# A fourth split buffer for some weight chunks of a hybrid decoder step, with the low parts moved one place forward

## The chip, the cores and the metric

The kernel runs on all 8 cores of one Trainium2 chip. Each core computes 128 of the 1024 prompt positions and one of the 8 sample sequences (4 positions), so 132 columns in all, and each core reads all weights. The time is that of the slowest core, in microseconds (us).

## The reference, cut to what matters

One layer of a decoder. Here `x` is the residual stream, `n(.)` an RMS norm, `mem` 256 memory tokens.

```python
h = x + W_out[ window_attention(n1) ; gated_groupnorm(retention(n1)) ],  n1 = n(x), projected by W_in
q = n(h) @ w_xq                    # 4 heads of 256
mk, mv = n(mem) @ w_xk, n(mem) @ w_xv
h = h + softmax(q @ mk.T / 16) @ mv @ w_xo
h = h + square(relu(n(h) @ w_up)) @ w_down
y = n(h)
```

Besides `y`, the keys, values and retention states are returned. Everything is float32.

## The kernel before, in words

**Chunks.** Every weight matrix is cut into chunks of 1024 rows by 256 columns, 1 MB each, held as 128 partitions x 8 blocks x 256. `CHUNKS` lists them in the order of use: the input projection, `mk0..3`, `mv0..2`, `out0..3` (W_out), `xq0..3`, `mv3`, `xo0..3`, `up0..15`, and the 16 `dn` chunks. SyncE's queue loads them into a ring of raw buffers (`HOME`), each as soon as the low part of the buffer's last chunk has been made.

**The split.** All but the `dn` chunks are multiplied in two parts. ScalarE copies the raw chunk, rounded, into `whi` (`hi(name)`, line 503, the copy at line 501). VectorE subtracts that from the raw chunk and leaves the rest, in bfloat16, in `wlo` (`lo(name)`, line 1184, the subtraction at line 1189). TensorE then runs 16 matmuls on the high part (`hi_product`, line 744) and 16 on the low part (`lo_product`, line 754); `own(name)` is both, and adds one to `unit_done`. Chunk number w lies in split buffer w % 3, so `hi(name)` waits until TensorE is done with the chunk three places earlier.

**The banks.** A unit's sums go to one of two pairs of PSUM banks, in turn. `begin(name)` makes TensorE wait until the unit two places earlier has been read out of its pair. For `out` and `xo` units that is VectorE's `added(name, n, j)` (lines 1433 and 1436), two additions into the residual stream; for `up` units it is `up_sum` (line 1531); for `xq` units `summed` (line 1212).

**From the residual stream to the next product.** After `added` of part j, ScalarE's `residual_pieces(j, ...)` (lines 640 to 646) makes two rounded copies for the high parts `a_hl` and two bfloat16 copies `a_bf`. VectorE's `residual_lo(j, ...)` (line 1443) waits for the first two and makes the low parts of `a_hl`. GpSimd squares the two new blocks (`squared`, lines 454 and 457) for the norm. `first_two` (line 1063) runs `xq0` and `xq1` (later `up0` and `up1`) on the first six blocks, then the norm's sum, then the last two blocks.

**Order.** There is no scheduler: every engine works through its own list, as written, and an instruction that waits holds up all behind it on that engine. Counts on semaphores tie the lists together; `w_hi` and `w_lo` count chunks, so the parts are made in the order of `SPLIT` on each engine. The stretch that the change touches runs from `out0` to the first `up` chunks. `sc` (scores of window and cross attention, 8 KB per partition) and `pT` (transposed probabilities) are scratch of the attention stages.

The cross attention's output is taken by `cross_piece(i)` (ScalarE, line 669) and `cross_lo(i)`, `sample_lo(i)` (VectorE, line 1476 on, subtraction at line 1194) into `b_hl` and `b_bf`, on which `xo0..3` run.

Of the kernel before, what the change touches and what calls it, by code (L numbers as in the profile page):

```python
# [183 lines left out]
def layer(nc, io):  # L184
    with ExitStack() as ctx:
        top = [(nc.sbuf_base + 31) // 32 * 32]

        def place(name, shape, dt=F32, at=None):
            size = int(np.prod(shape[1:])) * (2 if dt == BF16 else 4)
            if at is None:  # L190
                at = top[0]
                top[0] = at + (size + 31) // 32 * 32
            return nc.alloc_sbuf_tensor_at(name, shape, dt, offset=at), at
# [303 lines left out]
        def _(act):  # L497
            st = Steps(act, S("act_steps"))

            def copy(out, in_, scale=1.0):  # L500
                return act.activation(out, in_, ACT.Copy, scale=scale)  # L501

            def hi(name):

                c = C[name]
                act.wait_ge(*raw_ready(c))
                w = W[name]
                if w >= N_SPLIT:
                    act.wait_ge(S("unit_done"), USED[SPLIT[w - N_SPLIT]])
                copy(whi[:, w % N_SPLIT], raw_of(c)).then_inc(S("w_hi"), 1)  # L510

            def piece(hi_out, bf_out, src):

                copy(hi_out, src).then_inc(S("x_hi"), 1)
                copy(bf_out, src).then_inc(S("x_hi"), 1)
# [168 lines left out]
            act.wait_ge(S("sx_turned"), 1)  # L684
            copy(sxpT[:].rearrange("p a t -> p (a t)"), ps[:, 1, 0:2 * P]).then_inc(S("sx_pT"), 1)
            hi("xo2")
            for i in range(2):
                cross_piece(i)
                act.wait_ge(S("sx_out"), i + 1)
                piece(b_hl[:, 4 * i:4 * i + 4, 0, P:T], b_bf[:, 4 * i:4 * i + 4, P:T], sample_sums(i))  # L690
            hi("xo3")
            residual_pieces(0, 1, G_MLP)
            hi("up0")
            residual_pieces(1, 1, G_MLP)
            residual_pieces(2, 1, G_MLP)
            hi("up1")
            residual_pieces(3, 1, G_MLP)
            hi("up2")
            warm(ACT.Sqrt)
            root(5, rstd[:], ps[:, 7, 0:T], 1.0 / D, eps_n, newton[0])  # L700
            act.wait_ge(S("mem_stored"), 32)
# [6 lines left out]
                act.activation(hid[:, 2 * j:2 * j + 2, :], tmp[:, b], ACT.Square).then_inc(S("hidden"), 1)  # L708

            for j in range(16):  # L710
                if j + 3 < 16:
                    hi(f"up{j + 3}")
                hidden(j)
            warm(ACT.Sqrt)
            act.wait_ge(S("residual"), 24)
# [4 lines left out]
        def _(pe):  # L720
# [15 lines left out]

            def hi_product(name, chunk, hl, k0=0, first=True, ready=None, blocks=range(KB)):

                s, b, w = W[chunk] % N_SPLIT, bank_pair(name), 2 * hl.shape[-1]
                for m in range(2):  # L740
                    for k in blocks:
                        if ready is not None and m == 0:
                            ready(k)
                        pe.matmul(ps[:, b + m, 0:w], whi[:, s, k, m * P:(m + 1) * P], hl[:, k0 + k].rearrange("p a t -> p (a t)"),  # L744
                                  start=first and k == 0, stop=False, skip_group_check=True)

            def lo_product(name, chunk, bf, k0=0, last=True, blocks=range(KB)):

                s, b, w = W[chunk] % N_SPLIT, bank_pair(name), bf.shape[-1]
                if blocks[0] == 0:  # L750
                    lo_there(chunk)
                for m in range(2):
                    for k in blocks:
                        mm = pe.matmul(ps[:, b + m, 0:w], wlo[:, s, k, m * P:(m + 1) * P], bf[:, k0 + k, :],  # L754
                                       start=False, stop=last and k == KB - 1, skip_group_check=True)
                if blocks[-1] == KB - 1:
                    mm.then_inc(S("unit_done"), 1)
# [177 lines left out]
            def mem_keys(j, m):  # L935

                name = f"mk{j}"
                if m == 0:
                    begin(name, name)
                else:  # L940
                    lo_there(name)
                s, b = W[name] % N_SPLIT, bank_pair(name) + m
                for k in range(KB):
                    w = whi[:, s, k, m * P:(m + 1) * P]
                    pe.matmul(ps[:, b, 0:NM], w, mhi[:, k, :], start=k == 0, stop=False)  # L945
                    pe.matmul(ps[:, b, 0:NM], w, mlo[:, k, :], start=False, stop=False)  # L946
                lo_there(name)
                for k in range(KB):
                    mm = pe.matmul(ps[:, b, 0:NM], wlo[:, s, k, m * P:(m + 1) * P], mbf[:, k, :], start=False, stop=k == KB - 1)  # L949
                if m == 1:  # L950
                    mm.then_inc(S("unit_done"), 1)

            def mem_half(j, m):

                name = f"mv{j}"
                if m == 0:
                    begin(name, name)
                s, b, c = W[name] % N_SPLIT, bank_pair(name) + m, slice(m * P, (m + 1) * P)
                for k in range(KB):
                    pe.matmul(ps[:, b, 0:CW], mhi[:, k, c], whi[:, s, k, :], start=k == 0, stop=False)  # L960
                    pe.matmul(ps[:, b, 0:CW], mlo[:, k, c], whi[:, s, k, :], start=False, stop=False)  # L961
                lo_there(name)
                for k in range(KB):
                    mm = pe.matmul(ps[:, b, 0:CW], mbf[:, k, c], wlo[:, s, k, :], start=False, stop=k == KB - 1)
                if m == 1:
                    mm.then_inc(S("unit_done"), 1)

# [213 lines left out]
        def _(dve):  # L1181
            st = Steps(dve, S("dve_steps"))

            def lo(name):

                c = C[name]
                w = W[name]
                dve.wait_ge(S("w_hi"), w + 1)
                dve.tensor_tensor(wlo[:, w % N_SPLIT], raw_of(c), whi[:, w % N_SPLIT].bitcast(F32), ALU.subtract).then_inc(S("w_lo"), 1)  # L1189

            def piece_lo(name, out, src, hi_part, in_psum=False):

# [286 lines left out]
            def sample_lo(i):  # L1479
                piece_lo(f"so{i}", b_hl[:, 4 * i:4 * i + 4, 1, P:T], sample_sums(i), b_hl[:, 4 * i:4 * i + 4, 0, P:T], True)  # L1480
# [170 lines left out]
```

## Time and profile before

| | us |
|---|---|
| three runs | 344.09, 345.93, 364.89 (median 345.93) |
| the profiled execution's own time | 345.14 |
| its span on the slowest core (core 2) | 343.4 |
| spans of the eight cores | 337.4 to 343.4 |
| busy in that span: TensorE matmul, VectorE, ScalarE, GpSimd | 321.5, 219.0, 158.7, 30.2 |

The span is from the first to the last instruction of core 2; 1.74 us of the execution lie outside it. Times in rows are counted from the span's start on the core that the group names, core 2 if none. A row of the timeline says: start, duration, engine, source line, operation, output <- inputs, shape, count, and in brackets how long the engine sat idle before it and what ended that. Several instructions can stand merged in a row. Engines: PE is TensorE, DVE VectorE, ACT ScalarE, POOL GpSimd.

### The profile page before, as it was taken

How to read it: one execution, taken by the hardware profiler on the slowest of the kernel's cores; microseconds unless marked ns; L12 is line 12 of the kernel's file. 1: busy time of each engine (PE TensorE's matmuls, PEld its weight loads, DVE VectorE, ACT ScalarE, POOL GpSimd, SP SyncE). 2: the span in 40 equal slices, each digit the busy share in tenths (PEclk: the TensorE clock that was granted, in tenths of full speed). 3: DMA queues.
4: the chain of work that ended last, by engine and by line, in shares of the span. 5: the costliest groups of instructions: out<-in, count | busy, mean ns of one | idle time of the engine just before them, and what ended most of it. 6: DMA issues, size and time to landing. Idle time of an engine off the chain costs nothing.

```text
span 343.4 us, 6405 instructions; the slowest of 8 cores (337.4 to 343.4 us)
## 1 busy us (share of the span) xinstructions
PE 321.5 (94%) x2748; PEld 297.5 (87%) x2748; DVE 219.0 (64%) x299; ACT 158.7 (46%) x231; POOL 30.2 (9%) x36
## 2 busy tenths in 40 slices
PE   7899999599999999999988999987899999999991
PEld 6789988499789899989978799987899999999991
DVE  1545979983689743589999995789999810010104
ACT  1347645082534623553769354878899620000001
POOL 0000006600000000002240000310000000120200
PEclk9999999879999999999999999999999999999997
DMA  6999999960333695313987739999999998883001
GB/s 97 339 290 324 345 388 284 314 224 2 122 124 122 180 318 181 141 42 84 288 287 240 253 122 280 318 324 342 340 334 335 336 351 293 312 257 123 0 2 63
DMA packets 13788, 78.30 MB, mean 228 GB/s; under 512 B 1784, under 2 KB 2304, under 8 KB 5824
## 3 DMA queue, kind: packets, MB, share of 16 engines
q1 hardware_dynamic: 13312, 77.21, 69.2%
q0 software_dynamic: 304, 0.66, 0.6%
q8 instruction: 22, 0.36, 0.4%
q10 hardware_dynamic: 144, 0.03, 0.1%
q14 instruction: 6, 0.05, 0.0%
HBM read 76.69 MB, written 1.33 MB: 227 GB/s over the span
## 4 chain that ended last, share of the span: by engine, by line
PE 67%; DVE 25%; issue 3%; DMA 3%; ACT 1%; SPq 0%; DVEq 0%
PE ps L1174 17%; PE ps L744 15%; DVE wlo L1189 9%; PE ps L754 7%; PE ps L820 6%; PE ps L828 6%; DMA krg<-w_in 3%; PE ps L945 3%; PE ps L946 2%; PE ps L949 2%; DVE a_hl L1443 2%; PE ps L778 1%; PE ps L1115 1%; PE ps L930 1%; DVE small L1293 1%
## 5 line engine op out<-in xcount | busy, mean ns | idle before, releaser
L1189 DVE TENSOR_TENSOR wlo<-raw,whi 128x2048 bf16<-128x2048 f32 x44 | 100.5, 2287 | 6.4 <-ACT whi L501 6.1
L501 ACT ACTIVATE whi<-raw 128x2048 fp32r<-128x2048 f32 (+1 forms) x45 | 84.0, 1871 | 32.6 <-PE ps L754 12.9
L744 PE MATMUL ps<-a_hl,whi 128*128 128x264 f32 x448 | 64.5, 296 | 7.1 <-DVE sc L1279 3.9
L744 PEld LDWEIGHTS ps<-a_hl,whi 128*128 128x128 f32 x448 | 58.2, 193 | 8.8 <-issue 8.4
L1174 PE MATMUL ps<-hid,raw 128*128 128x132 f32 x512 | 57.8, 276 | 0.0
L1174 PEld LDWEIGHTS ps<-hid,raw 128*128 128x128 f32 x512 | 57.7, 190 | 0.0
L1538 DVE TENSOR_TENSOR tmp<-ps,rstd 128x264 f32<-128x264 f32 x4 | 1.7, 432 | 54.2 <-PE ps L1174 54.2
L754 PE MATMUL ps<-a_bf,wlo 128*128 128x132 bf16 x448 | 32.3, 224 | 1.9 <-DVE wlo L1189 1.9
L754 PEld LDWEIGHTS ps<-a_bf,wlo 128*128 128x128 bf16 x448 | 27.0, 99 | 3.9 <-issue 2.3
L716 ACT ACTIVATE sq<-x 128x264 f32<-128x264 f32 x1 | 0.4, 422 | 56.9 <-DVE x L1540 56.9
L820 PE MATMUL ps<-krg,pri_xt 128*128 128x256 f32 x112 | 25.7, 382 | 0.1
L828 PE MATMUL ps<-pri_kw,pri_x 128*128 128x256 f32 x112 | 25.5, 382 | 0.0
L820 PEld LDWEIGHTS ps<-krg,pri_xt 128*128 128x128 f32 x112 | 20.8, 190 | 3.9 <-issue 0.7
L828 PEld LDWEIGHTS ps<-pri_kw,pri_x 128*128 128x128 f32 x112 | 21.0, 192 | 2.6
L454 POOL TENSOR_TENSOR sq<-x 128x264 f32<-128x264 f32 x11 | 9.1, 827 | 123.3 <-DVE x L1540 90.3
L744 PE MATMUL ps<-b_hl,whi 128*128 128x264 f32 x128 | 17.7, 289 | 0.7 <-DVE x L1436 0.6
L744 PEld LDWEIGHTS ps<-b_hl,whi 128*128 128x128 f32 x128 | 16.1, 188 | 1.0 <-issue 1.0
L945 PE MATMUL ps<-mhi,whi 128*128 128x256 f32 x64 | 16.4, 294 | 0.0
L960 PE MATMUL ps<-whi,mhi 128*128 128x256 f32 x64 | 16.2, 293 | 0.0
L946 PE MATMUL ps<-mlo,whi 128*128 128x256 f32 x64 | 15.5, 281 | 0.0
L961 PE MATMUL ps<-whi,mlo 128*128 128x256 f32 x64 | 15.3, 279 | 0.0
L1531 DVE TENSOR_REDUCE tmp<-ps 128x264 f32<-128x528 f32 x16 | 11.1, 702 | 3.2 <-PE ps L754 3.2
(237 smaller groups left out, 428.9 us busy)
## 6 DMA issues: line engine op xcount, KB each, us to landing
raw<-w_up SPq DMA_DIRECT2D x16, 1024.0 KB, 11.3
raw<-w_dn SPq DMA_DIRECT2D x16, 1024.0 KB, 9.6
raw<-w_in SPq DMA_DIRECT2D x7, 1024.0 KB, 10.1
raw<-w_mk SPq DMA_DIRECT2D x4, 1024.0 KB, 10.7
raw<-w_mv SPq DMA_DIRECT2D x4, 1024.0 KB, 6.2
raw<-w_out SPq DMA_DIRECT2D x4, 1024.0 KB, 6.1
raw<-w_xq SPq DMA_DIRECT2D x4, 1024.0 KB, 8.4
raw<-w_xo SPq DMA_DIRECT2D x4, 1024.0 KB, 6.2
```

The costliest lines, as they stand in the source:

```text
L501: return act.activation(out, in_, ACT.Copy, scale=scale)
L744: pe.matmul(ps[:, b + m, 0:w], whi[:, s, k, m * P:(m + 1) * P], hl[:, k0 + k].rearrange("p a t -> p (a t)"), start=first and k == 0, stop= ...
L754: mm = pe.matmul(ps[:, b + m, 0:w], wlo[:, s, k, m * P:(m + 1) * P], bf[:, k0 + k, :], start=False, stop=last and k == KB - 1, skip_group_ ...
L820: mm = pe.matmul(ps[:, bank_pair(f"pk{n}"), 0:RH * RQ], pri_xt[n % 3][:, k, :], krg[:, k, :], start=k == 0, stop=k == KB - 1)
L828: mm = pe.matmul(ps[:, 4 + f // 2, f % 2 * 2 * P:(f % 2 + 1) * 2 * P], pri_x[n % 4][:, f * P:(f + 1) * P], pri_kw[n % 2][:], start=n == 0 ...
L945: pe.matmul(ps[:, b, 0:NM], w, mhi[:, k, :], start=k == 0, stop=False)
L946: pe.matmul(ps[:, b, 0:NM], w, mlo[:, k, :], start=False, stop=False)
L960: pe.matmul(ps[:, b, 0:CW], mhi[:, k, c], whi[:, s, k, :], start=k == 0, stop=False)
L961: pe.matmul(ps[:, b, 0:CW], mlo[:, k, c], whi[:, s, k, :], start=False, stop=False)
L1174: mm = pe.matmul(ps[:, b + i, 0:T], w[:, k, i * P:(i + 1) * P], hid[:, g * KB + k, :], start=g == 0 and k == 0, stop=g == 3 and k == KB - ...
L1189: dve.tensor_tensor(wlo[:, w % N_SPLIT], raw_of(c), whi[:, w % N_SPLIT].bitcast(F32), ALU.subtract).then_inc(S("w_lo"), 1)
L1531: dve.tensor_reduce(tmp[:, b], halves(pair(name, 2 * T)), AX.X, ALU.add).then_inc(S("up_summed"), 1)
```

## The change

A fourth pair of split buffers is laid over scratch of the attention stages: `whi_3` over `sc`, `wlo_3` over the first half of `pT`. A table says which chunk uses which buffer: up to `mv2` and `out0` it is the old cycle of three; `out1`, `xq1`, `xo3` and each fourth `up` chunk (3, 7, 11, 15) use the fourth; and the others are dealt anew over the first three. `hi` now waits for the chunk that last used the same buffer. ScalarE makes `xo3`'s and the first `up` chunks' high parts one place earlier, VectorE makes the low parts of `out3` to `up2` one place earlier. Where the scratch is still needed, a wait is added: for `state_added` ahead of `out1`'s high part, for `cross_turned` ahead of `xo3`'s, for `cross_out` ahead of `xo3`'s low part.

```diff
+    at = {n: i % 3 for i, n in enumerate(SPLIT[:W["out1"]])}
+    at |= {"out1": 3, "out2": 1, "out3": 2, "xq0": 0, "xq1": 3, "xq2": 1, "xq3": 2, "mv3": 0, "xo0": 1, "xo1": 2, "xo2": 0, "xo3": 3}
+    at |= {f"up{j}": (1, 2, 0, 3)[j % 4] for j in range(16)}
...
+        whi_3, _ = place("whi_3", [P, KB, CW], F32R, at=at_sc)
+        wlo_3, _ = place("wlo_3", [P, KB, CW], BF16, at=at_pT)
...
-                w = W[name]
-                if w >= N_SPLIT:
-                    act.wait_ge(S("unit_done"), USED[SPLIT[w - N_SPLIT]])
-                copy(whi[:, w % N_SPLIT], raw_of(c)).then_inc(S("w_hi"), 1)
+                for b in before_in_split(name)[-1:]:
+                    act.wait_ge(S("unit_done"), USED[b])
+                copy(split_hi(name), raw_of(c)).then_inc(S("w_hi"), 1)
...
+            act.wait_ge(S("state_added"), 1)
             piece(b_hl[:, 4:8, 0, :], b_bf[:, 4:8, :], zmix[:, 4:8, :])
...
             hi("xo2")
+            act.wait_ge(S("cross_turned"), 2)
+            hi("xo3")
             for i in range(2):
                 cross_piece(i)
                 act.wait_ge(S("sx_out"), i + 1)
                 piece(b_hl[:, 4 * i:4 * i + 4, 0, P:T], b_bf[:, 4 * i:4 * i + 4, P:T], sample_sums(i))
-            hi("xo3")
+            hi("up0")
             residual_pieces(0, 1, G_MLP)
-            hi("up0")
             residual_pieces(1, 1, G_MLP)
+            hi("up1")
             residual_pieces(2, 1, G_MLP)
-            hi("up1")
+            hi("up2")
             residual_pieces(3, 1, G_MLP)
-            hi("up2")
...
             for j in range(16):
-                if j + 3 < 16:
-                    hi(f"up{j + 3}")
+                if j == 0:
+                    hi("up3")
+                if j + 4 < 16:
+                    hi(f"up{j + 4}")
                 hidden(j)
...
             lo("out2")
+            lo("out3")
...
             added("out0", 0, 0)
-            lo("out3")
             residual_lo(0, G_X, "x")
+            lo("xq0")
             added("out1", 0, 1)
+            residual_lo(1, G_X, "x")
             added("out2", 0, 2)
-            residual_lo(1, G_X, "x")
             residual_lo(2, G_X, "x")
-            lo("xq0")
+            lo("xq1")
             added("out3", 0, 3)
             residual_lo(3, G_X, "x")
-            lo("xq1")
             summed("xq0", xq[:, 0:2, :])
...
             sample_lo(1)
+            dve.wait_ge(S("cross_out"), 2)
+            lo("xo3")
             added("xo0", 1, 0)
-            lo("xo3")
+            lo("up0")
             residual_lo(0, G_MLP, "u")
             added("xo1", 1, 1)
             added("xo2", 1, 2)
             residual_lo(1, G_MLP, "u")
             residual_lo(2, G_MLP, "u")
-            lo("up0")
+            lo("up1")
             added("xo3", 1, 3)
             residual_lo(3, G_MLP, "u")
-            lo("up1")
             lo("up2")
```

VectorE's list from the additions of `out0` to those of `out3`, before. `wlo` rows are low parts (here of `out3` and `xq0`), `x_53` rows the additions of `added`, `a_hl` rows `residual_lo`.

```order
L1433 TENSOR_TENSOR x_53<-ps,x_53 128x264 [waits unit_done,silu]
L1436 TENSOR_TENSOR x_53<-ps,x_53 128x264 [waits residual]
L1189 TENSOR_TENSOR wlo<-raw,whi 128x2048 [waits w_hi,residual]
L1443 SCALAR_TENSOR_TENSOR a_hl<-x_53,par,a_hl 128x132 [waits x_hi]
L1443 SCALAR_TENSOR_TENSOR a_hl<-x_53,par,a_hl 128x132
L1433 TENSOR_TENSOR x_53<-ps,x_53 128x264 [waits unit_done]
L1436 TENSOR_TENSOR x_53<-ps,x_53 128x264 [waits residual]
L1433 TENSOR_TENSOR x_53<-ps,x_53 128x264 [waits unit_done,residual]
```

The same place after the change; the line numbers are 27 or 28 higher.

```order
L1216 TENSOR_TENSOR wlo<-raw,whi 128x2048 [waits w_hi] x2
L1461 TENSOR_TENSOR x_53<-ps,x_53 128x264 [waits unit_done,silu]
L1464 TENSOR_TENSOR x_53<-ps,x_53 128x264 [waits residual]
L1471 SCALAR_TENSOR_TENSOR a_hl<-x_53,par,a_hl 128x132 [waits x_hi,residual]
L1471 SCALAR_TENSOR_TENSOR a_hl<-x_53,par,a_hl 128x132
L1216 TENSOR_TENSOR wlo<-raw,whi 128x2048 [waits w_hi]
L1461 TENSOR_TENSOR x_53<-ps,x_53 128x264 [waits unit_done]
L1464 TENSOR_TENSOR x_53<-ps,x_53 128x264 [waits residual]
L1471 SCALAR_TENSOR_TENSOR a_hl<-x_53,par,a_hl 128x132 [waits x_hi,residual]
```

`out3`'s low part has moved from behind the additions of `out0` to ahead of them (the second of the `x2`), and `xq0`'s from behind those of `out2` to ahead of those of `out1`. In the same way `xq1`'s now stands ahead of the additions of `out3`. ScalarE's list has not changed in this stretch.

ScalarE's list at the pieces of the `xo` stage, before. `whi` rows are high parts (`xo3`, `up0`, `up1`), `a_hl` and `a_bf` rows `residual_pieces`.

```order
L501 ACTIVATE whi<-raw 128x2048
L501 ACTIVATE a_hl<-x_53,par 128x132 x2
L501 ACTIVATE a_bf<-x_53,par 128x132 x2
L501 ACTIVATE whi<-raw_121 128x2048
L501 ACTIVATE a_hl<-x_53,par 128x132 x2
L501 ACTIVATE a_bf<-x_53,par 128x132 x2
L501 ACTIVATE a_hl<-x_53,par 128x132 x2
```

After the change, from the high part of `up0` on.

```order
L526 ACTIVATE whi<-raw_123 128x2048
L526 ACTIVATE a_hl<-x_53,par 128x132 x2
L526 ACTIVATE a_bf<-x_53,par 128x132 x2
L526 ACTIVATE a_hl<-x_53,par 128x132 x2
L526 ACTIVATE a_bf<-x_53,par 128x132 x2
L526 ACTIVATE whi<-raw_124 128x2048
L526 ACTIVATE a_hl<-x_53,par 128x132 x2
```

`up0` (`raw_123`) has taken the place of `xo3`, which went ahead of the cross attention's pieces, and `up1` (`raw_124`) now stands between the pieces of parts 1 and 2.

## Rows read from the trace of the kernel before

**Rows 1.** Chain of waits: start us, us, what; two pieces of it
```profile
204.72 2.02 PE ps L1115 x16
...
277.21 57.67 PE ps L1174 x512
```

**Rows 2.** Timeline of PE, out1's end to the first cross scores
```profile
169.75 2.18 PE L744 MATMUL ps<-b_hl,whi 128*128 128x264 f32 x16
...
173.52 2.18 PE L744 MATMUL ps<-b_hl,whi 128*128 128x264 f32 x16 [0.63 <-DVE x L1436]
...
179.15 0.86 PE L754 MATMUL ps<-a_bf,wlo 128*128 128x132 bf16 x12 [0.96 <-DVE wlo L1189]
179.96 1.70 PE L744 MATMUL ps<-a_hl,whi 128*128 128x264 f32 x12
...
182.88 0.41 PE L754 MATMUL ps<-a_bf,wlo 128*128 128x132 bf16 x4
...
188.69 2.22 PE L1092 MATMUL ps<-mkT,xq 128*128 128x256 f32 x8 [0.97 <-DVE xq L1217]
```

**Rows 3.** Timeline of DVE, out and xq stage
```profile
168.90 0.43 DVE L1436 TENSOR_TENSOR x<-ps,x 128x264 f32<-128x264 f32 x1
169.37 2.29 DVE L1189 TENSOR_TENSOR wlo<-raw,whi 128x2048 bf16<-128x2048 f32 x1
171.58 0.99 DVE L1443 SCALAR_TENSOR_TENSOR a_hl<-x,par,a_hl 128x132 fp32r<-128x132 f32 x2
...
179.38 0.43 DVE L1436 TENSOR_TENSOR x<-ps,x 128x264 f32<-128x264 f32 x1
...
183.39 0.70 DVE L1212 TENSOR_REDUCE xq<-ps 128x264 f32<-128x528 f32 x1
...
188.20 0.43 DVE L1217 TENSOR_TENSOR xq<-xq,rstd 128x264 f32<-128x264 f32 x1
```

**Rows 4.** Timeline of ACT, pieces of part 0 and xq0's high part
```profile
169.37 0.70 ACT L501 ACTIVATE a_hl<-x,par 128x132 fp32r<-128x132 f32 x2 [0.34 <-DVE x L1436]
...
170.57 1.90 ACT L501 ACTIVATE whi<-raw 128x2048 fp32r<-128x2048 f32 x1
```

**Rows 5.** Timeline of POOL, out stage
```profile
169.42 2.72 POOL L454 TENSOR_TENSOR sq<-x 128x264 f32<-128x264 f32 x1 [9.83 <-DVE x L1436]
173.45 0.63 POOL L454 TENSOR_TENSOR sq<-x 128x264 f32<-128x264 f32 x1 [1.31 <-DVE x L1436]
```

**Rows 6.** Line 1443 alone: ns min/median/max, first and last start, forms
```profile
L1443 DVE SCALAR_TENSOR_TENSOR a_hl<-x,par,a_hl x16: 343/356/906, 171.6 to 228.4; 128x132 fp32r<-128x132 f32 x16
```

**Rows 7.** Timeline of DVE, xo stage and first up chunks
```profile
208.14 0.69 DVE L1194 TENSOR_TENSOR b_hl<-ps,b_hl 128x512 fp32r<-128x512 f32 x1 [1.36 <-ACT b_bf L501]
...
226.83 0.43 DVE L1436 TENSOR_TENSOR x<-ps,x 128x264 f32<-128x264 f32 x1
...
234.28 0.97 DVE L1200 RECIPROCAL rstd<-rstd 128x132 f32<-128x132 f32 x1
```

**Rows 8.** Timeline of PE, xo stage and first up chunks
```profile
211.86 1.23 PE L744 MATMUL ps<-b_hl,whi 128*128 128x264 f32 x8
...
227.41 1.71 PE L744 MATMUL ps<-a_hl,whi 128*128 128x264 f32 x12
...
233.90 2.17 PE L744 MATMUL ps<-a_hl,whi 128*128 128x264 f32 x16 [1.65 <-DVE tmp L1531]
...
241.61 2.19 PE L744 MATMUL ps<-a_hl,whi 128*128 128x264 f32 x16 [1.65 <-DVE tmp L1531]
```

**Rows 9.** Timeline of PE, window and retention stage, core 6
```profile
54.65 3.72 PE L828 MATMUL ps<-pri_kw,pri_x 128*128 128x256 f32 x16 [0.32 <-DVE pri_kw L1271]
...
68.12 5.41 PE L828 MATMUL ps<-pri_kw,pri_x 128*128 128x256 f32 x16 [2.12 <-DVE pri_kw L1271]
```

**Rows 10.** Timeline of PE, core 2
```profile
66.77 3.86 PE L744 MATMUL ps<-a_hl,whi 128*128 128x264 f32 x16 [3.85 <-DVE sc L1279]
```

**Rows 11.** Windows: stretch, busy (x) of PE, PEld, DVE, ACT, POOL, clock, DMA
```profile
66.00:70.00 4.00, 3.23 (x15) 3.27 (x16) 3.83 (x10) 1.63 (x8) 0.00 (x0) 0.50 1.02 341
```

More of the change, by code:

```diff
@@ L69, with split_slots, before_in_split @@
 HOME = homes()
+def split_slots():
+    at = {n: i % 3 for i, n in enumerate(SPLIT[:W["out1"]])}
+    at |= {"out1": 3, "out2": 1, "out3": 2, "xq0": 0, "xq1": 3, "xq2": 1, "xq3": 2, "mv3": 0, "xo0": 1, "xo1": 2, "xo2": 0, "xo3": 3}
+    at |= {f"up{j}": (1, 2, 0, 3)[j % 4] for j in range(16)}
+    return at
+SPLIT_AT = split_slots()
+def before_in_split(name):
+    return [n for n in SPLIT[:W[name]] if SPLIT_AT[n] == SPLIT_AT[name]]
 def before_in_home(name):
@@ L340, in raw_of, with split_hi, split_lo @@
             return raw[:, home] if home < N_RAW else areas[home][:]
+        def split_hi(name):
+            return whi[:, SPLIT_AT[name]] if SPLIT_AT[name] < N_SPLIT else whi_3[:]
+        def split_lo(name):
+            return wlo[:, SPLIT_AT[name]] if SPLIT_AT[name] < N_SPLIT else wlo_3[:]
         def cross_sums(i):
@@ L737, in hi_product @@
             def hi_product(name, chunk, hl, k0=0, first=True, ready=None, blocks=range(KB)):
-                s, b, w = W[chunk] % N_SPLIT, bank_pair(name), 2 * hl.shape[-1]
+                part, b, w = split_hi(chunk), bank_pair(name), 2 * hl.shape[-1]
                 for m in range(2):
@@ L743, in hi_product @@
                             ready(k)
-                        pe.matmul(ps[:, b + m, 0:w], whi[:, s, k, m * P:(m + 1) * P], hl[:, k0 + k].rearrange("p a t -> p (a t)"),
+                        pe.matmul(ps[:, b + m, 0:w], part[:, k, m * P:(m + 1) * P], hl[:, k0 + k].rearrange("p a t -> p (a t)"),
                                   start=first and k == 0, stop=False, skip_group_check=True)
             def lo_product(name, chunk, bf, k0=0, last=True, blocks=range(KB)):
-                s, b, w = W[chunk] % N_SPLIT, bank_pair(name), bf.shape[-1]
+                part, b, w = split_lo(chunk), bank_pair(name), bf.shape[-1]
                 if blocks[0] == 0:
@@ L753, in lo_product @@
                     for k in blocks:
-                        mm = pe.matmul(ps[:, b + m, 0:w], wlo[:, s, k, m * P:(m + 1) * P], bf[:, k0 + k, :],
+                        mm = pe.matmul(ps[:, b + m, 0:w], part[:, k, m * P:(m + 1) * P], bf[:, k0 + k, :],
                                        start=False, stop=last and k == KB - 1, skip_group_check=True)
@@ L941, in mem_keys @@
                     lo_there(name)
-                s, b = W[name] % N_SPLIT, bank_pair(name) + m
+                b = bank_pair(name) + m
                 for k in range(KB):
-                    w = whi[:, s, k, m * P:(m + 1) * P]
+                    w = split_hi(name)[:, k, m * P:(m + 1) * P]
                     pe.matmul(ps[:, b, 0:NM], w, mhi[:, k, :], start=k == 0, stop=False)
@@ L948, in mem_keys @@
                 for k in range(KB):
-                    mm = pe.matmul(ps[:, b, 0:NM], wlo[:, s, k, m * P:(m + 1) * P], mbf[:, k, :], start=False, stop=k == KB - 1)
+                    mm = pe.matmul(ps[:, b, 0:NM], split_lo(name)[:, k, m * P:(m + 1) * P], mbf[:, k, :], start=False, stop=k == KB - 1)
                 if m == 1:
@@ L957, in mem_half @@
                     begin(name, name)
-                s, b, c = W[name] % N_SPLIT, bank_pair(name) + m, slice(m * P, (m + 1) * P)
+                b, c =  bank_pair(name) + m, slice(m * P, (m + 1) * P)
                 for k in range(KB):
-                    pe.matmul(ps[:, b, 0:CW], mhi[:, k, c], whi[:, s, k, :], start=k == 0, stop=False)
-                    pe.matmul(ps[:, b, 0:CW], mlo[:, k, c], whi[:, s, k, :], start=False, stop=False)
+                    pe.matmul(ps[:, b, 0:CW], mhi[:, k, c], split_hi(name)[:, k, :], start=k == 0, stop=False)
+                    pe.matmul(ps[:, b, 0:CW], mlo[:, k, c], split_hi(name)[:, k, :], start=False, stop=False)
                 lo_there(name)
                 for k in range(KB):
-                    mm = pe.matmul(ps[:, b, 0:CW], mbf[:, k, c], wlo[:, s, k, :], start=False, stop=k == KB - 1)
+                    mm = pe.matmul(ps[:, b, 0:CW], mbf[:, k, c], split_lo(name)[:, k, :], start=False, stop=k == KB - 1)
                 if m == 1:
@@ L1186, in lo @@
                 c = C[name]
-                w = W[name]
-                dve.wait_ge(S("w_hi"), w + 1)
-                dve.tensor_tensor(wlo[:, w % N_SPLIT], raw_of(c), whi[:, w % N_SPLIT].bitcast(F32), ALU.subtract).then_inc(S("w_lo"), 1)
+                dve.wait_ge(S("w_hi"), W[name] + 1)
+                dve.tensor_tensor(split_lo(name), raw_of(c), split_hi(name).bitcast(F32), ALU.subtract).then_inc(S("w_lo"), 1)
             def piece_lo(name, out, src, hi_part, in_psum=False):
```

## Prediction

> **What bounds the kernel now.** I read the cores first, then the chain of waits, then the timelines of TensorE, VectorE and ScalarE beside each other, from 160 to 245 us. The chain of waits shows two kinds of stretch. Where `xo`, `up` and `dn` run it lies on TensorE, as in the piece of 57.67 us for all 512 `dn` matmuls; from the group norm to the first values of the cross attention at 204.72 us it lies on VectorE, piece after piece [rows 1]. So in that VectorE stretch, whatever makes VectorE's list longer or makes it wait shows in the time one for one. TensorE itself has stops there, 0.63 us ahead of `out3`, 0.96 us in `xq0` for the low part, and 0.97 us ahead of the cross scores [rows 2], and twice 1.65 us ahead of `up2` and `up4`, each ended by VectorE's sum of the unit that holds the banks [rows 8]. Together that is 5.9 us, and it is about all that a better order could win.
>
> **The change part by part.** No matmul, copy or subtraction is added or taken away: the same low parts (2.2 us of VectorE each, from 169.37 to the next start at 171.58 [rows 3]) and high parts (1.90 us of ScalarE [rows 4]) are made, with the same loads. So the sum is a sum of waits. I walk the lists in the order that the changed kernel has, with the lengths of the rows, in the clock of core 2.
>
> *Up to `out2`'s low part: nothing.* `out1`'s high part needs no buffer to come free any more, but VectorE makes the low parts up to `out2` without a gap, until the additions of `out0`, the second of which starts at 168.90 [rows 3]; an earlier high part does not help it. The added wait for `state_added` stands ahead of pieces that wait for VectorE's product anyway; behind it on ScalarE stand only those pieces. Were this cover gone, the cost would be a part of one high part, 1.9 us; I take 0.
>
> *`out3`'s low part ahead of the additions of `out0`.* The second addition ended at 168.90 + 0.43 = 169.33 [rows 3]; with 2.2 us ahead of it, it ends at 171.53. `out2` uses the banks that these additions read, so it starts at 171.7 instead of 169.75 [rows 2]. TensorE stands 1.9 us where it did not stand.
>
> *`xq0`'s low part ahead of the additions of `out1`.* ScalarE's list is the old one here: pieces of part 0, then `xq0`'s high part. The pieces start when the additions end, and the high part follows 1.2 us later (169.37 to 170.57) and takes 1.9 [rows 4]: 171.6 + 1.2 + 1.9 = 174.7. VectorE's low part waits for it, with the additions of `out1`, long ready, queued behind it: 174.8 + 2.2 + 0.9 for two additions = 177.9. TensorE waits for these to start `out3`: 178.0 instead of 173.52 [rows 2], a stop of 3.4 us.
>
> *Then the same once more for `xq1`.* Pieces of part 1 from 177.9, whose first half (0.70 [rows 4]) VectorE waits for: 178.7. Its two low parts for them take 0.99 where they met a square on GpSimd [rows 3, 5]; single ones take 0.36 as a rule and up to 0.91 us [rows 6]. In the new order they fall together with GpSimd's addition of squares, which follows the same additions of `out1`. Two at 0.36 would be 0.7, with one at 0.91 it is 1.3; I take 0.99, the row of such a pair. By the Trainium skill (SBUF — State Buffer, "Who interferes with whom") a VectorE instruction with two inputs in SBUF and a GpSimd instruction that reads SBUF shut each other out, and the one that came first holds the port. The trace agrees: a square of 0.63 us took 2.72 us while a low part ran [rows 5]. By the rule the pair would pay the remainder of one GpSimd instruction, which lies inside the bounds above. So 179.6; two additions for `out2`, 180.5; pieces of part 2 and `xq1`'s high part, 180.5 + 1.2 + 1.9 = 183.7; its low part, 185.9; two additions for `out3`, 186.85. Before, these ended at 179.38 + 0.43 = 179.81 [rows 3]. `xq1` needs their banks and starts at 187.0 instead of 179.96 [rows 2]: 7.0 us late.
>
> *What comes back.* `xq1`'s low part is then already made, 2.2 us. But `xq0` itself ends 182.88 + 0.41 - 179.96 = 3.3 us after `xq1`'s start [rows 2], at 190.3, and VectorE's sum of `xq0` waits for that, with `xq2`'s low part and the norm queued behind it. From that sum to the scaled `xq0` it is 188.20 - 183.39 = 4.8 us [rows 3], work that does not change. So 195.1 instead of 188.20: 6.95 us late. From there to 204.72 VectorE's list is the old one, and nothing gives time back. Term: **+6.95 us**.
>
> *The `xo` stage* (times again as before the change, without that shift). `xo3`'s high part goes ahead of the cross attention's pieces on ScalarE, so VectorE's first subtraction moves from 208.14 [rows 7] by 1.8 us, and `xo0` from 211.86 [rows 8] to 213.1, since `xo2`'s low part (2.2) still stands between. `up0`'s high part now waits for `xo0`'s buffer (slot 1), with the pieces of part 0 queued behind it, and the high part of `up1` holds up the pieces of part 2. The additions of `xo3` end at 229.5 instead of 226.83 + 0.43 = 227.26 [rows 7], and `up1` starts 2.3 us late at 229.7 [rows 8]. But afterwards only `up2`'s low part stands ahead of the sum of `up0`, not two. `up2` starts at 234.3, when TensorE is done with `up1`, instead of at 233.90; the norm's reciprocal starts at 235.0 instead of 234.28 [rows 7], and the two low parts and the sum behind it move `up4` from 241.61 to 242.35 [rows 8]. Term: **+0.75 us** (0 if ScalarE's order costs nothing in the end, 2.3 if nothing of the delay at `up1` is caught up). After `up4` one chunk takes TensorE longer than VectorE, and TensorE goes through to the end as before.
>
> *The clock of TensorE.* New stops of 1.9, 3.4 and 3.3 us arise in the `out` and `xq` units, and the one ahead of `up4` grows from 1.65 to 2.2 us. After a stop of 3.85 us, 16 matmuls took 3.86 us [rows 10] instead of some 2.18 [rows 2], at a granted clock of 0.50, the lower level of 1.2 GHz [rows 11]. After 2.12 us on core 6, 16 took 5.41 us instead of 3.72 [rows 9]. After the two stops of 1.65 us they took 2.17 and 2.19 [rows 8]: no loss. For `up4` the price lies between 0 (the stops of 1.65) and 1.7 (2.12, 5.41 less 3.72); 2.2 is nearer to 2.12, so I take 1.7. In the `out` and `xq` units I take 0: a slow `out3` ends within the wait ahead of `xq1`, and shortens that stop. Term: **+1.7 us**.
>
> *Sum.* 6.95 + 0.75 + 1.7 = 9.4 us on the profiled execution's 345.14 us: 354.5 us. That execution lies within 0.8 us of the median of the runs, 345.93.
>
> **The rivals.**
>
> *A: the same delays, no loss of clock.* For it: the stops of 1.65 us cost nothing, and only the slowest core counts. Against it: core 6 after 2.12 us. 345.14 + 7.7 = 352.8 us. Chance 0.2.
>
> *B: the clock falls in the `xq` units too.* TensorE's stop ahead of `xq1` is some 3 us; falling there, `xq0` ends later and VectorE's sum with it, at 3.86 - 2.18 = 1.7 us for the first 16 matmuls alone [rows 2, 10]. Against it: if the clock falls at `out3`, the second stop shrinks. 356.2 us and up. Chance 0.16. The Trainium skill (TensorE: Matmul & The Clock Gate, "What's actually happening", Part 1) describes the lower clock as the default, which activity releases. By that rule each of the long stops would be followed by a slow stretch, also this one, which is what B says; the trace agrees for 3.85 us, and no row shows the stops of the new kernel.
>
> *C: faster, since the parts are there earlier.* TensorE's 0.96 us in `xq0` [rows 2] and the two stops of 1.65 us [rows 8] go: 345.14 - 4.3 = 340.9 us. It decides if ScalarE has the high parts of `xq0` and `xq1` ready when VectorE comes to them. Against it: ScalarE's list gives them only behind the pieces that wait for VectorE's additions. Chance 0.06.
>
> *D: no change.* VectorE waits more and later less, so that `xq0` is scaled at the old time. This would need some 7 us of idle time of VectorE between 179.8 and 188.2 to be given back, but in these 8.4 us it has two low parts, the norm and the sums to make. About 345 us. Chance 0.13, for what I have read wrongly.
>
> **How the numbers follow.** The forecast has 0.45. About 2% is what a measurement of this kernel can tell from no change: 6.9 us, a time of 352.0. The forecast and B lie above that, 0.61, of which I take off 0.06 for a size misjudged, and half of A: slower 0.65. Faster has C, 0.06; within 2% has D, half of A and those 0.06, in all 0.29. The range leaves out C and a part of D and of B's upper end: 347 to 359 us. The likeliest case's own range is 352.5 to 356.5.
>
> **What would show it.** Right: ahead of `out3` TensorE stops 3 us or more for VectorE's additions, ahead of `xq1` 2 to 3.5 us; VectorE's low parts of `xq0` and `xq1` each have 1.7 us or more of idle time ended by ScalarE's high part; the first scores of `xq0` start about 7 us later, counted from `out0`'s start, and the first values of the cross attention as well; `up4` has a longer stop, with matmuls at the lower clock behind it. Wrong: if the high parts of `xq0` and `xq1` come without VectorE waiting, or if the delay at the scores is under 4 us, the walk through ScalarE's list has failed; if the delay is there but gone at `up4`, the `xo` term is wrong; if there is no slow stretch behind the stops, the clock's term.

## The result, and the profile after

| | us |
|---|---|
| before, median of four runs | 345.72 |
| changed kernel, median of four runs (356.34, 357.85, 358.19, 399.19) | 358.02 |
| ratio, 95% interval | 1.0361 (1.0332 to 1.0390) |
| the profiled execution of the changed kernel, its span on the slowest core (core 3) | 356.34, 354.4 |

The change makes the kernel 3.6% slower. In some executions of most kernels here one die or both ran far longer at a lower clock, the 399.19 among them; the ratios leave these out.

To see where the time went I cut the timeline of TensorE into stages between starts of the same matmuls, on each core: from the first matmul of `out0` to the first cross scores, from there to the first matmul of the cross values, to the first of `xo0`, to the first of `dn`, to the end. On core 3 of the changed kernel, for example, `out0` starts at 162.79 and the scores at 194.54, so the first stage is 31.75.

| kernel | out0 to scores | to values | to xo0 | to dn | to end |
|---|---|---|---|---|---|
| before, all cores | 24.8 | 16.0 | 7.1 | 65.2 | 66.3 to 66.6 |
| changed | 31.75 to 32.0 on five cores, 33.3 to 33.4 on cores 0, 1, 5 | 16.0 | 8.6 | 67.8 on six cores, 68.9 on 0 and 3 | 66.3 to 66.6 |

So the time is lost in three places: 6.9 us or more ahead of the scores, 1.4 us ahead of `xo0`, 2.6 to 3.7 us in the `xo` and `up` units. Core 3 loses 12.1 us in all; its `out0` began 1.09 us sooner than that of core 2 before, hence a span only 11.0 longer. The rest is untouched.

The chain of waits, core 3, the stretch that answers to [rows 1]: start, duration, engine, output, line.

```profile
167.35 2.29 DVE wlo L1216
...
170.01 0.44 DVE x L1464
...
171.77 1.81 ACT whi L526
...
173.61 2.29 DVE wlo L1216
...
176.28 0.44 DVE x L1464
...
180.80 1.81 ACT whi L526
...
182.63 2.29 DVE wlo L1216
```

Before, ScalarE's high parts had no place in this stretch. Now the chain runs from VectorE's additions (`x`) to ScalarE's high part (`whi`) and back to VectorE's low part (`wlo`), twice, for `xq0` and `xq1`. The timeline of VectorE on the same core shows the idle time in brackets; it answers to [rows 3, 7].

```profile
171.28 0.62 DVE L1471 SCALAR_TENSOR_TENSOR a_hl<-x,par,a_hl 128x132 fp32r<-128x132 f32 x2 [0.84 <-ACT a_hl L526]
173.61 2.29 DVE L1216 TENSOR_TENSOR wlo<-raw,whi 128x2048 bf16<-128x2048 f32 x1 [1.70 <-ACT whi L526]
...
177.55 1.11 DVE L1471 SCALAR_TENSOR_TENSOR a_hl<-x,par,a_hl 128x132 fp32r<-128x132 f32 x2 [0.84 <-ACT a_hl L526]
...
180.31 1.11 DVE L1471 SCALAR_TENSOR_TENSOR a_hl<-x,par,a_hl 128x132 fp32r<-128x132 f32 x2 [0.84 <-ACT a_hl L526]
182.63 2.29 DVE L1216 TENSOR_TENSOR wlo<-raw,whi 128x2048 bf16<-128x2048 f32 x1 [1.21 <-ACT whi L526]
...
189.24 0.71 DVE L1239 TENSOR_REDUCE xq<-ps 128x264 f32<-128x528 f32 x1 [2.04 <-PE ps L782]
...
215.78 0.69 DVE L1221 TENSOR_TENSOR b_hl<-ps,b_hl 128x512 fp32r<-128x512 f32 x1 [3.15 <-ACT b_bf L526]
```

VectorE waits 1.70 and 1.21 us for the two high parts, with ready additions queued behind. It also waits 0.84 us for ScalarE's pieces of parts 0, 1 and 2 (the `a_hl` rows), as no low part stands between additions and pieces any more; before, those rows follow without a wait (part 0 in [rows 3]). Later it waits 3.15 us where 1.36 stood ahead of the first subtraction for `xo0` [rows 7]. What TensorE makes of it, from `out0` to `up4`, core 3; it answers to [rows 2, 8].

```profile
162.79 2.19 PE L772 MATMUL ps<-b_hl,whi 128*128 128x264 f32 x16
...
170.59 2.17 PE L772 MATMUL ps<-b_hl,whi 128*128 128x264 f32 x16 [1.72 <-DVE x L1464]
...
176.86 3.52 PE L772 MATMUL ps<-b_hl,whi 128*128 128x264 f32 x16 [3.14 <-DVE x L1464]
...
185.88 1.69 PE L772 MATMUL ps<-a_hl,whi 128*128 128x264 f32 x12 [2.11 <-DVE x L1464]
...
194.54 2.22 PE L1120 MATMUL ps<-mkT,xq 128*128 128x256 f32 x8 [0.92 <-DVE xq L1244]
...
216.00 1.85 PE L1152 MATMUL ps<-sxpT,vx 128*128 128x4 f32 x16
219.15 2.10 PE L772 MATMUL ps<-b_hl,whi 128*128 128x264 f32 x8 [1.31 <-DVE b_hl L1221]
...
238.23 1.69 PE L772 MATMUL ps<-a_hl,whi 128*128 128x264 f32 x12 [1.09 <-DVE x L1464]
...
251.04 2.80 PE L772 MATMUL ps<-a_hl,whi 128*128 128x264 f32 x16 [2.00 <-DVE tmp L1559]
```

Two things are to be read here: stops (in brackets) and matmuls that are slow behind some of them. `out2` is at full speed after 1.72 us (2.17); `out3` after 3.14 us is not (3.52); eight matmuls of `xo0` take 2.10 after 1.31 us, where they took 1.23 [rows 8]; 16 of `up4` take 2.80 after 2.00 us. The windows of core 3 say at which clock (columns as in [rows 11]).

```profile
213.50:216.50 3.00, 3.00 (x29) 3.00 (x29) 0.72 (x2) 2.70 (x6) 0.00 (x0) 1.00 0.97 310
...
219.50:222.50 3.00, 3.00 (x19) 2.89 (x19) 2.14 (x1) 0.00 (x0) 0.00 (x0) 0.50 0.93 265
...
251.00:254.00 3.00, 2.96 (x20) 2.88 (x21) 3.00 (x3) 2.84 (x4) 0.00 (x0) 0.73 1.02 279
```

Ahead of the stop at `xo0` the granted clock is 1.00 (2.4 GHz), behind it 0.50 (1.2 GHz); behind the stop at `up4` a part of the window is at the lower level. On seven cores the clock also fell at `out3`, and on cores 0, 1 and 5 at `xq1`; on core 0, `out3` ran at full speed (2.18 us after a stop of 3.12). Core 1:

```profile
183.17 2.32 PE L772 MATMUL ps<-a_hl,whi 128*128 128x264 f32 x12 [2.31 <-DVE x L1464]
```

There 12 matmuls take 2.32 instead of 1.69, and with the slow ones behind them the scores come 1.5 to 1.65 us later still.

### The profile page after: what moved, and what is told of

Same layout as the page of the kernel before. It is cut to its first block, busy times and chain, and to the rows that moved or that the text cites. A ratio compares the mean times of both kernels' runs of the same rounds, so it can differ in the third digit from the quotient of the medians.

```text
span 354.4 us, 6406 instructions; the slowest of 8 cores (349.1 to 354.4 us)
## 1 busy us (share of the span) xinstructions
PE 328.3 (93%) x2748; PEld 304.0 (86%) x2748; DVE 218.0 (62%) x299; ACT 157.7 (45%) x231; POOL 28.0 (8%) x36
## 4 chain that ended last, share of the span: by engine, by line
PE 66%; DVE 21%; ACT 5%; issue 4%; DMA 3%; DVEq 0%; SPq 0%; ACTq 0%
PE ps L1202 16%; PE ps L772 15%; DVE wlo L1216 8%; PE ps L782 7%; PE ps L848 6%; PE ps L856 6%; ACT whi L526 3%; PE ps L973 2%; PE ps L974 2%; PE ps L977 2%; PE ps L806 2%; DMA raw<-w_xo 2%; DMA x<-x_own 2%; PE ps L839 1%; PE ps L958 1%
## 5 line engine op out<-in xcount | busy, mean ns | idle before, releaser
L772 PE MATMUL ps<-a_hl,whi 128*128 128x264 f32 x448 | 65.5, 299 | 9.8 <-DVE sc L1306 3.8
L772 PEld LDWEIGHTS ps<-a_hl,whi 128*128 128x128 f32 x448 | 59.0, 196 | 11.6 <-issue 8.3
L782 PE MATMUL ps<-a_bf,wlo 128*128 128x132 bf16 x448 | 33.2, 228 | 0.0
L772 PE MATMUL ps<-b_hl,whi 128*128 128x264 f32 x128 | 21.0, 324 | 6.2 <-DVE x L1464 4.9
L772 PEld LDWEIGHTS ps<-b_hl,whi 128*128 128x128 f32 x128 | 19.2, 222 | 6.6 <-issue 5.2
L479 POOL TENSOR_TENSOR sq<-x 128x264 f32<-128x264 f32 x11 | 6.9, 631 | 137.6 <-DVE x L1568 90.5
```

Source lines behind the costliest of these rows:

```text
L772: pe.matmul(ps[:, b + m, 0:w], part[:, k, m * P:(m + 1) * P], hl[:, k0 + k].rearrange("p a t -> p (a t)"), start=first and k == 0, stop=Fa ...
L782: mm = pe.matmul(ps[:, b + m, 0:w], part[:, k, m * P:(m + 1) * P], bf[:, k0 + k, :], start=False, stop=last and k == KB - 1, skip_group_ch ...
```

## The experiments

The theory: VectorE's new order in the `out` and `xq` stage costs 6.9 us, `xo3`'s earlier high part 1.4 ahead of `xo0`, and the rest is the clock behind new stops. Rivals: that the fourth buffer itself costs (its waits or its place in memory); that ScalarE's list alone is at fault; that the time behind `xo0` is waits, not clock. A table of the stages of all kernels follows the last experiment.

**VectorE's old order in the out and xq stage.** The rest of the change stays.

```diff
-            lo("out3")
...
             added("out0", 0, 0)
+            lo("out3")
             residual_lo(0, G_X, "x")
-            lo("xq0")
             added("out1", 0, 1)
-            residual_lo(1, G_X, "x")
             added("out2", 0, 2)
+            residual_lo(1, G_X, "x")
             residual_lo(2, G_X, "x")
-            lo("xq1")
+            lo("xq0")
             added("out3", 0, 3)
             residual_lo(3, G_X, "x")
+            lo("xq1")
```

> The changed kernel, with VectorE's low parts of out3, xq0 and xq1 put back to their old places behind the additions; four buffers, ScalarE's order and the xo stage stay as changed. Theory (waiting chain through ScalarE's pieces and high parts): the 1.7, 3.1 and 1 to 2 us stops ahead of out2, out3 and xq1 go back to none, 0.6 and none, the first cross scores come 6.7 us earlier, so about 351.3 us. Rival (the fourth buffer over scratch, and the chunks dealt anew, make the parts late): no change, about 358.

Measured: 347.79, 348.71 and 350.01 us, ratio 1.0076 (1.0004 to 1.0149). The first stage is 24.80 us on all cores again: the whole 6.9 us lies in this order. The time came out below what was expected, since the clock fell less often: nowhere at `xq1`, and at `xo0` and `up4` not on all cores. Behind the same stops, in one execution of one list, the last stage but one took 64.76 us on cores 2 and 5, 66.2 to 66.3 on 0 and 1, and 67.8 on the other four. `up4` on core 2, then on core 3:

```profile
240.63 2.21 PE L772 MATMUL ps<-a_hl,whi 128*128 128x264 f32 x16 [2.00 <-DVE tmp L1559]
```

```profile
242.87 2.79 PE L772 MATMUL ps<-a_hl,whi 128*128 128x264 f32 x16 [2.00 <-DVE tmp L1559]
```

A stop of 2.00 us on both, full speed behind one and slow matmuls behind the other. Each such stretch costs 1.5 us (64.76, 66.2, 67.8).

**ScalarE's high parts of xq0 and xq1 moved forward as well**, so that VectorE's new order finds them made.

```diff
-            residual_pieces(0, 0, G_X)
             hi("xq0")
+            residual_pieces(0, 0, G_X)
+            hi("xq1")
             residual_pieces(1, 0, G_X)
             residual_pieces(2, 0, G_X)
-            hi("xq1")
```

> The changed kernel, with ScalarE's high part of xq0 ahead of the pieces of part 0 and that of xq1 ahead of the pieces of part 1; VectorE's order stays as changed. Theory: VectorE's idle time ahead of the two low parts (1.7 and 1.2 us, ended by ScalarE's high part) goes, the low parts still stand ahead of the additions: about 3 us less, 355. Rival (the low parts' place alone makes the loss): VectorE still waits for the pieces in between, so no more than 1 us less, 357 to 358.

Measured: 354.2 to 354.5 us, ratio 1.0235 (1.0182 to 1.0287). The first stage is 28.7 to 29.9 us: 1.8 to 3.1 of the 6.9 us came back. VectorE, core 3, the low parts of `xq0` and `xq1` (`wlo`), which had 1.70 and 1.21 us of waiting ahead of them in the changed kernel, and the low parts of the pieces (`a_hl`):

```profile
172.29 0.62 DVE L1471 SCALAR_TENSOR_TENSOR a_hl<-x,par,a_hl 128x132 fp32r<-128x132 f32 x2 [0.84 <-ACT a_hl L526]
172.83 2.29 DVE L1216 TENSOR_TENSOR wlo<-raw,whi 128x2048 bf16<-128x2048 f32 x1
...
176.77 1.12 DVE L1471 SCALAR_TENSOR_TENSOR a_hl<-x,par,a_hl 128x132 fp32r<-128x132 f32 x2 [0.84 <-ACT a_hl L526]
...
179.53 1.11 DVE L1471 SCALAR_TENSOR_TENSOR a_hl<-x,par,a_hl 128x132 fp32r<-128x132 f32 x2 [0.84 <-ACT a_hl L526]
180.56 2.28 DVE L1216 TENSOR_TENSOR wlo<-raw,whi 128x2048 bf16<-128x2048 f32 x1
```

TensorE on the same core, `out3` and `xq1`:

```profile
176.07 2.18 PE L772 MATMUL ps<-b_hl,whi 128*128 128x264 f32 x16 [1.34 <-DVE x L1464]
...
183.80 1.70 PE L772 MATMUL ps<-a_hl,whi 128*128 128x264 f32 x12 [1.09 <-DVE x L1464]
```

The waits for the two high parts are gone on this core, 3.1 us of the stage, and the stops are shorter (1.34 for 3.14, 1.09 for 2.11), but they stay. `out3`'s low part still stands ahead of the first additions, and VectorE still waits 0.84 us three times for the pieces, which a low part covered in the old order. So moving ScalarE's high parts is not enough, and that rival falls. On cores 0 and 3 the stage takes 28.7 us; on the others loads came in between. On core 1, for example, ScalarE waited 2.44 us for the load of `xq0`'s chunk, with the pieces now queued behind it, and on core 6 it waited 6.65 us for that of `out3`.

**xo3's high part behind the cross attention's pieces.**

```diff
-            act.wait_ge(S("cross_turned"), 2)
-            hi("xo3")
             for i in range(2):
                 cross_piece(i)
...
+            act.wait_ge(S("cross_turned"), 2)
+            hi("xo3")
             hi("up0")
```

> The changed kernel, with ScalarE's high part of xo3 back behind the pieces of the cross attention; all else as changed. Theory: the 1.3 us stop ahead of xo0 goes, and with it the slow matmuls in xo0, 1.1 us at up4 on most cores and 2.1 us on the slowest: 356 to 357. Rival (the loss between xo0 and up4 comes from the high parts of up0 and up1 among the pieces and from up0 waiting for xo0's buffer): no change at up4, about 358.

Measured: no ratio; one time, 354.19 us, can be compared, and the trace is read on cores 2 to 7. The stage to `xo0` is 7.14 us again, and TensorE (core 3: `xo0`, `xo3`, `up4`) shows:

```profile
217.57 1.23 PE L772 MATMUL ps<-b_hl,whi 128*128 128x264 f32 x8
...
227.19 2.17 PE L772 MATMUL ps<-b_hl,whi 128*128 128x264 f32 x16 [0.54 <-DVE x L1464]
...
247.41 3.69 PE L772 MATMUL ps<-a_hl,whi 128*128 128x264 f32 x16 [2.00 <-DVE tmp L1559]
```

With the stop ahead of `xo0` gone, its matmuls take 1.23 on these cores. So the stop made both losses there, its own length and the clock's. `up4` keeps its stop and, on four of the six cores, the lower clock. On the two cores without it the stretch from the values to `dn` takes 72.4 us, where it took 72.3 before: what the `xo` stage lost by waits came from this one place.

**TensorE kept busy in the stops ahead of xo0 and up4.** Matmuls into an idle bank, whose results nobody reads; the lists are otherwise those of the changed kernel.

```diff
+            keep_busy(12)
             for x in ("o0", "so0"):
                 operand(x)
...
             for j in range(2, 16):
+                if j == 4:
+                    keep_busy(18)
                 own(f"up{j}", a_hl, a_bf)
```

> The changed kernel, with 12 matmuls of 256 columns without use on TensorE in the stop ahead of xo0, and 18 in the stop ahead of up4, each filling it. The starts of xo0 and up4 stay as late by VectorE's waits. Theory (the lower granted clock behind the two stops costs 1.6 us each): xo0 and up4 run at the full clock, 2.5 to 3.5 us less, about 355. Rival (the slow matmuls come from something else, or the delays alone count): no change, or up to 0.5 us more, 358 to 358.5.

Measured: 353.98 to 355.06 us, ratio 1.0235 (1.0189 to 1.0281). TensorE, core 3, the filling (L823) and what comes behind it, and the windows there:

```profile
218.09 1.47 PE L823 MATMUL ps<-still 128*128 128x256 bf16 x12
219.51 1.20 PE L772 MATMUL ps<-b_hl,whi 128*128 128x264 f32 x8
...
246.66 2.13 PE L823 MATMUL ps<-still 128*128 128x256 bf16 x18
248.83 2.19 PE L772 MATMUL ps<-a_hl,whi 128*128 128x264 f32 x16
```

```profile
219.50:222.50 3.00, 3.00 (x33) 2.90 (x33) 2.52 (x3) 0.00 (x0) 0.00 (x0) 1.00 0.99 317
```

`xo0` starts as late as in the changed kernel (the stage takes 8.56 us), but the clock stays at 1.00, and the stage from `xo0` to `dn` takes 64.75 us on every core, where it took 67.8 or 68.9. So 3.05 us of the loss are the clock, 4.1 on cores 0 and 3. What is left is waits: 6.94 + 1.42 - 0.44 = 7.9 us.

**The buffers alone**: the fourth buffer, its table and its waits, with both engines' lists in the old order.

> The changed kernel's four buffers, dealt as changed, with the added waits, but every high and low part at its old place on ScalarE and VectorE. Theory (the whole loss comes from the order): as before the change, 345.7, within 1 us; first cross scores 24.8 us after out0's start, xo0 7.1 us after the first cross values. Rival (buffers over scratch, their waits or the new dealing cost something): 1 us or more above that.

Measured: ratio 0.9991 (0.9965 to 1.0017), and all stages are those of before. The fourth buffer costs nothing and brings nothing by itself, and that rival falls.

**The sums first, with three buffers.** The kernel before, with VectorE's sum of each `up` unit ahead of the next low part, and the norm's inversion behind the last sum.

```diff
             lo("up1")
-            lo("up2")
...
             up_sum(0)
+            lo("up2")
             up_sum(1)
-            st.did(invert(6, rstd[:], newton))
             lo("up3")
...
             for j in range(2, 16):
+                up_sum(j)
                 if j + 2 < 16:
                     lo(f"up{j + 2}")
-                up_sum(j)
+            st.did(invert(6, rstd[:], newton))
```

> The kernel before, three buffers, with VectorE's list changed in the up stage alone: the sum of up0 ahead of up2's low part, each later sum ahead of the low part that stood before it, and the norm's inversion (2.3 us, needed only by the dn sums) behind the last up sum. Theory: TensorE's two stops of 1.65 us go, and what the earlier start of up2 adds, 3 to 3.7 us in all: about 342.2. Rival (the stops only move, since up low parts come later): no change, 345.7.

Measured: 342.26 us median, ratio 0.9899 (0.9871 to 0.9928). TensorE, core 2, the end of `up1`, then `up2` and `up4`, which had stops of 1.65 us each [rows 8]:

```profile
228.59 1.11 PE L754 MATMUL ps<-a_bf,wlo 128*128 128x132 bf16 x16
229.50 2.18 PE L744 MATMUL ps<-a_hl,whi 128*128 128x264 f32 x16
...
235.41 2.18 PE L744 MATMUL ps<-a_hl,whi 128*128 128x264 f32 x16
```

Both stops are gone, and the stage is 3.7 us shorter. That is 0.2 us more for each stop than its 1.65: without a stop, a row starts 0.2 us ahead of the end that the profile models for the row before it (`up1` to 228.59 + 1.11 = 229.70, `up2` from 229.50).

**Four buffers, with lists made to fit.** The changed kernel with VectorE's old order in the `out` and `xq` stage (as in the first experiment), `xo3`'s high part between the two cross pieces, `up1`'s high part ahead of the pieces of part 1, its low part behind the additions of `xo3`, and the sums first.

```diff
             for i in range(2):
+                if i == 1:
+                    act.wait_ge(S("cross_turned"), 2)
+                    hi("xo3")
                 cross_piece(i)
...
-            residual_pieces(1, 1, G_MLP)
             hi("up1")
+            residual_pieces(1, 1, G_MLP)
...
-            lo("up1")
             added("xo3", 1, 3)
             residual_lo(3, G_MLP, "u")
-            lo("up2")
+            lo("up1")
```

> Four buffers; the out and xq stage in the old order; ScalarE makes xo3's high part between the two halves of the cross attention's pieces, up1's ahead of the pieces of part 1, up2's ahead of those of part 3; VectorE makes the low parts of xo3 and up0 where the change put them and that of up1 behind the additions of xo3; and the up stage's sums and inversion as in the kernel that changes these alone. Theory: no stop ahead of xo0, so no lower clock in it; the fourth buffer then fills VectorE's idle time ahead of xo0's additions and takes away the 0.95 us stop in up0: 1.1 us less than the three-buffer kernel with the sums first, about 341. Rival (the fourth buffer can bring nothing): the same as that kernel, 342.2, or slower.

Measured: 340.62 us median (339.62 to 341.39), ratio 0.9854 (0.9817 to 0.9891): faster than both kernels, by 1.5% than the one before. TensorE, core 2, `out3`, the second half of `xq0`, `xo0`, `up2`:

```profile
174.00 2.20 PE L773 MATMUL ps<-b_hl,whi 128*128 128x264 f32 x16 [0.62 <-DVE x L1464]
...
179.63 0.86 PE L783 MATMUL ps<-a_bf,wlo 128*128 128x132 bf16 x12 [0.96 <-DVE wlo L1217]
...
212.34 1.22 PE L773 MATMUL ps<-b_hl,whi 128*128 128x264 f32 x8
...
231.29 2.18 PE L773 MATMUL ps<-a_hl,whi 128*128 128x264 f32 x16
```

From `xo0` to `dn` there is no stop left; the stage takes 60.3 us, 1.2 less than in the experiment before. That is a stop of 0.99 us in `up0`, which stands there with three buffers, and again the 0.2 us of a row that follows without a stop. Whether three buffers with a better order would do as well was not tried.

**The same, with mv3 read out ahead of xo0's low part.**

```diff
-            lo("xo0")
             mem_kept(3)
+            lo("xo0")
             lo("xo1")
```

> As the four-buffer kernel with the new order, and besides mv3's sums are read out ahead of xo0's low part on VectorE. Theory: the cross values start when mv3 is done, 0.3 us earlier: about 340.7. Rival: xo0's low part comes late or VectorE waits for mv3, no gain or 0.5 us more.

Measured: 341.71 us median, ratio 0.9866 (0.9826 to 0.9905). The rival held: the values start no sooner (16.0 us), and `xo0` comes 0.35 us later, as the two low parts stand in one piece ahead of its subtraction. VectorE, core 2:

```profile
201.84 4.48 DVE L1217 TENSOR_TENSOR wlo<-raw,whi 128x2048 bf16<-128x2048 f32 x2
206.24 0.68 DVE L1222 TENSOR_TENSOR b_hl<-ps,b_hl 128x512 fp32r<-128x512 f32 x1
```

TensorE now stops for 0.2 us ahead of `xo0`, and behind that the clock fell on cores 3, 6 and 7, hence their 61.8 us in the table below. Core 3, where eight matmuls take 1.74 us instead of some 1.2:

```profile
206.37 1.74 PE L773 MATMUL ps<-b_hl,whi 128*128 128x264 f32 x8 [0.22 <-ACT b_hl L526]
```

The stages of all kernels, us; where cores differ, the ends over the cores (of the third experiment's kernel, cores 2 to 7). The last stage is 66.3 to 66.8 us in all and left out.

| kernel | out0 to scores | to values | to xo0 | to dn |
|---|---|---|---|---|
| before | 24.8 | 16.0 | 7.1 | 65.2 |
| changed | 31.75 to 33.4 | 16.0 | 8.6 | 67.8 to 68.9 |
| VectorE's old order | 24.8 | 16.0 | 8.6 | 64.8 to 67.9 |
| xq high parts forward | 28.7 to 29.9 | 16.0 | 8.6 | 64.8 to 67.9 |
| xo3's high part behind | 31.75 to 33.3 | 16.0 | 7.1 | 65.3 to 66.8 |
| TensorE kept busy | 31.75 to 33.4 | 16.0 | 8.6 (8.7 on core 5) | 64.75 |
| buffers alone | 24.8 | 16.0 | 7.1 | 65.1 |
| sums first, three buffers | 24.8 | 16.0 | 7.1 | 61.5 |
| four buffers, lists to fit | 24.8 (25.0 on core 5) | 16.0 | 7.1 | 60.3 |
| mv3 first | 24.8 | 16.0 | 7.5 | 60.2 to 61.8 |

## Why the prediction came out as it did

**The walk through the lists held.** The term was +6.95 us at the scores; on the cores without a fall of the clock at `xq1` it is 31.75 - 24.81 = 6.94. The stops on the way, forecast at 1.9, 3.4 and about 3.3, are 1.72, 3.14 and 0.9 to 2.4; the last is short because `out3` ran slowly (3.52 for 2.18) inside the wait ahead of `xq1`, as the prediction had it. That the order of VectorE's list causes this is shown by undoing it. The prediction laid most of it, behind the first 1.9 us, on waits for ScalarE, and the rows bear that out. `out3`'s low part puts the first additions 2.2 us back. From there to the additions of `out3`, VectorE stands still for 0.84 + 1.70 + 0.84 + 0.84 + 1.21 = 5.4 us, each time for ScalarE; in the kernel before it did not stand still there. Its pairs of low parts take 0.6 us less, which makes 7.0 us in all. The second experiment took away only the 1.70 and the 1.21 of this. One sign was missed: 1.7 us or more were forecast ahead of both low parts, but `xq1`'s waited 1.21, since VectorE's wait for the pieces of part 2 and its pair (0.84 and 1.11 us) come first, while ScalarE works on.

**A pair of low parts on VectorE**, taken at 0.99 us between 0.7 and 1.3, took 0.62 for part 0 and 1.11 for part 1 on core 3, where GpSimd's addition of squares ran beside the second (177.49 to 178.24).

**The xo stage held, a little small.** Forecast +0.75 us; measured without the clock 1.42 - 0.44 = +0.98, inside the bounds of 0 to 2.3. `up2`'s stop went, as forecast, and `up4`'s grew to 2.00 (forecast 2.2).

**The clock is the step that failed.** The prediction took one slow stretch, 1.7 us at `up4`. That one came, at 1.5 us. But the walk had made `xo0` 1.2 us late and priced that by its length alone: the paragraph on the clock doesn't list the stop. Behind it the clock fell on all eight cores of the profiled execution (at `xo0`'s first eight matmuls on five of them, in the next ones on the other three), 1.5 us on six and 2.6 on cores 0 and 3. And in the `xq` units, taken as 0, it fell at `xq1` on three cores of eight, at 1.5 to 1.65 us, which is rival B in part; on two of these it had fallen at `out3` as well, so a slow `out3` did not rule it out. By waits alone the kernel would be some 7.9 us slower, close to rival A's 7.7; the clock adds 3.1 to 4.1, and 1.5 more on some cores, where the forecast had 1.7. That is why the median lies 3.5 us above the forecast of 354.5. Which cores the clock fell on in the runs without a trace was not seen.

**The rivals.** C (faster) needed ScalarE's high parts of `xq0` and `xq1` to be ready, and even with them moved forward the kernel stays 2.4% slower. Its aim, the two stops of 1.65 us, could be had, but by the place of the sums and without a fourth buffer. D (no change) fell with the scores.

## What to carry to other kernels

A buffer more freed nothing here, as the list of the producer on the other engine stayed: when an instruction is moved forward on an engine that works in order, write down what its input's producer still has ahead of it, and what ready work now queues behind the wait. Put the reading out of a bank, for which TensorE waits, ahead of making parts that are needed a unit later, and what nobody waits for, such as the norm's inversion here, behind the stretch that is full. And give every new stop of TensorE two prices, its length and a slow stretch behind it (here 1.5 us).

## What was not expected of the hardware

A stop's length alone did not tell whether the clock fell. It fell on all eight cores after stops of only 1.3 us ahead of `xo0`, which follow matmuls of 128 and 4 columns, and in the last experiment on three cores after a stop of 0.2 us there, but not after 1.72 us ahead of `out2` or the stops of 1.65 us of before [rows 8]. Without a stop ahead of `xo0` it fell there on no core (before, buffers alone, sums first, four buffers with lists to fit). Nor did the list: in the first experiment the same stop of 1.3 us ahead of `xo0` was followed by slow matmuls on four cores and by full speed on four, and the stop of 2.00 us ahead of `up4` on six and on two. The Trainium skill (TensorE: Matmul & The Clock Gate, "Part 1: The HAM clock gate") says that the number of slow matmuls of one kernel differs from run to run; the trace agrees and shows it from core to core, at 0, 1.5 or 3 us for the stage. Why so short a stop is enough ahead of `xo0` stays open; no run changed the matmuls ahead of it. What was shown is the remedy: with the two stops filled, the clock stayed at 1.00 behind them on every core.
